# A transformer layer with mixture of experts: TensorE sums whole weighted rows of V in four PSUM banks shared by the two token tiles

## The chip, the cores and the metric

One NeuronCore of a Trainium2 chip runs the whole kernel; the other cores are idle. The metric is the device time in microseconds from launch to end. TensorE multiplies matrices into PSUM, VectorE and ScalarE work elementwise, GpSimd (POOL in the profile) issues the indirect gathers, SyncE (SP) the plain DMAs. PSUM has eight banks of 512 fp32 columns on 128 partitions.

## The reference

256 tokens of width 2048 pass through one layer: a hybrid attention mixer (stick-breaking and compressed/selected/window attention) and then an expert stage. The change touches only the second. There each token chooses, for each of 8 heads, 16 out of 16384 experts. An expert is one row of a table U and one row of a table V, 2048 fp32 values each:

```python
def peer_ffn(h, w_query, sub_keys, expert_u, expert_v):
    def chunk(xc):
        ...
        best_s, best_pos = lax.top_k(cand_s, PEER_TOPK)
        expert_idx = jnp.take_along_axis(cand_i, best_pos, axis=-1)
        g = jax.nn.softmax(best_s, axis=-1)
        u = expert_u[expert_idx]
        vv = expert_v[expert_idx]
        act = jax.nn.gelu(jnp.einsum('chkd,cd->chk', u, xc, preferred_element_type=jnp.float32))
        return jnp.einsum('chk,chkd->cd', (g * act).astype(vv.dtype), vv)
```

So for each token, 128 rows of U give 128 dot products, and the sum of 128 weighted rows of V is added to the residual x.

## The kernel before

The first 535 us or so hold norms, the input projection, attention and the output projection. The expert stage follows. It works in **picks**: tokens lie on the 128 partitions, in two tiles `t` of 128 tokens, and pick m (of 256 = 2 tiles x 8 heads x 16) fetches, for each of the tile's 128 tokens, its own row. One indirect DMA brings 128 rows of 8 KB, 1 MB.

All engines follow one loop over m from 0 to 275, written out. In step m, GpSimd issues the gather of row U(m) (L421) and, from m = 20 on (`LAG`), that of V(m-20) (L426). Both go to one ring of six buffers of 2048 columns (`ring`, `RING = 6`) in the order of issue: first twenty rows of U, then U and V in turn, and at the end twenty rows of V alone, V(236) to V(255). While the rows alternate, the rows of V use three of the six slots. `ring_free` (L406) makes GpSimd wait until the slot's former row is used up, by the counts `dotted` (rows of U), `added` and `pe_added` (rows of V).

In step m, VectorE makes the dot product of U(m) with the normalised tokens (L1084, 2048 columns), then a piece of the top-16 search of the next head (`head_part`, L1025 to L1080), and then the weighted addition of its half of V(m-20): columns 1024 to 2047 are multiplied by the pick's weight and added straight into the residual `X` (L1102). At the first pick of each head it computes the head's 16 weights (L1091). ScalarE makes from each weight a diagonal matrix (`pick_diag`, L616), up to four of which exist (`DIAGS`), so a diagonal waits for the matmuls of four picks earlier.

TensorE has the other half: its `pick_add` (L1443) multiplies the diagonal with columns 0 to 1023 of V(m-20), two matmuls of 512 columns, and accumulates over the tile's 128 picks in PSUM: tile 0 in banks 0 and 1, tile 1 in banks 2 and 3 (`psf[:, t * V_PE + c ...]`). Banks 4 to 7 serve the query projection, whose last three chunks run beside the picks: in the first eight steps of each of the first three heads TensorE has a `gemm_step` (L1156, 12 matmuls) ahead of its pick, with VectorE's `lo` and ScalarE's `hi_steps` preparing the weights. When a tile's 128 picks are in PSUM, VectorE's `tile_out` (L1104) adds the two banks to `X` (L1108); SyncE stores tile 0 (L343) and the two halves of tile 1 (L345, L347).

Of the kernel before, what the change touches and what calls it, by code (L numbers as in the profile page):

```python
# [7 lines left out]
ALU = mybir.AluOpType  # L8
# [8 lines left out]
D = 2048  # L17
TT = T // P
# [13 lines left out]
TOPK = 16  # L32
# [53 lines left out]
PICKS = HEADS * TOPK  # L86
# [2 lines left out]
RING = 6  # L89
LAG = 20  # L90
STEPS = PICKS + LAG
V_PE = 1024
DIAGS = 4


# [5 lines left out]
def v_place(m):  # L101

    return m + min(PICKS, m + LAG + 1)


def v_before(g):

    return sum(v_place(m) < g for m in range(PICKS))
# [12 lines left out]
def layer(nc, x, norm1_g, w_in, cmp_pe, cmp_k_w1, cmp_k_w2, cmp_v_w1, cmp_v_w2, q_norm_g, k_norm_g,  # L121
          rel_bias_table, sb_out_g, nsa_out_g, w_out, norm2_g, peer_w_query, peer_sub_keys,
          peer_expert_u, peer_expert_v, onehot, out):
    with ExitStack() as ctx:
# [5 lines left out]
        def sem(name):  # L130
            if name not in sems:
                sems[name] = ctx.enter_context(nc.semaphore(name))
            return sems[name]
# [16 lines left out]
        pick_w = sb("pick_w", [P, PICKS])  # L150
        exp_sum = sb("exp_sum", [P, HEADS])
        diag = sb("diag", [P, DIAGS, P])
        small = sb("small", [P, 320])
        ps = ctx.enter_context(nc.psum_tensor("ps", [P, 8, 512], F32))
        psf = ps[:, :, :].rearrange("p b n -> p (b n)")
# [108 lines left out]
        cmp_used = sem("cmp_used")  # L264
        out_stored = sem("out_stored")
        gathered = [sem(f"gathered{i}") for i in range(RING)]
        head_step, dotted, added, pe_added = sem("head_step"), sem("dotted"), sem("added"), sem("pe_added")

        def row_here(eng, g):

            eng.wait_ge(gathered[g % RING], 16 * (g // RING + 1))
            return ring[g % RING]
# [13 lines left out]
        @block.sync  # L286
        def _(sp):
            def load(slot, src, shape=None):
                dst = raw[:, slot, :]
                if shape:  # L290
                    dst = dst[:, 0:shape[0] * shape[1]].rearrange("p (a b) -> p a b", a=shape[0])
                sp.dma_start(dst, src).then_inc(raw_loaded[slot], 16)

            def chunk(src_k, c, signal, first):


                for s in range(STEPS_PER_CHUNK):
                    if first is not None or s >= RAW:
                        sp.wait_ge(signal, (0 if first is None else first) + s - (RAW if first is None else 0) + 1)
                    load(s % RAW, src_k[:, 2 * s:2 * s + 2, bass.ds(c * CHUNK, CHUNK)], (2, CHUNK))  # L300

            for t in range(TT):
                sp.dma_start(X[:, t, :], x_rows[:, t, :]).then_inc(sem(f"x_loaded{t}"), 16)
            for src, row, n in ((norm1_g[0], G_NORM1, 16), (norm2_g[0], G_NORM2, 16), (sb_out_g[0], G_MIX, 8),
                                (nsa_out_g[0], G_MIX + 8, 8), (q_norm_g[0], G_Q, 1), (k_norm_g[0], G_K, 1)):
                sp.dma_start(gain_rows[row:row + n, :], src.rearrange("(a n) -> a n", n=P)).then_inc(sem("gains_loaded"), 16)
            sp.dma_start(gain_rows[G_PE:G_ALL, :], cmp_pe[0]).then_inc(sem("gains_loaded"), 16)
            sp.dma_start(TABLE, rel_bias_table).then_inc(sem("table_loaded"), 16)
            sp.dma_start(ONEHOT, onehot).then_inc(sem("table_loaded"), 16)
            sp.dma_start(W_TAIL, win_k[:, :, COL_GATE:IN_COLS]).then_inc(sem("tail_loaded"), 16)  # L310
            for v, w2 in enumerate((cmp_k_w2, cmp_v_w2)):
                sp.dma_start(W2S[:, 2 * v:2 * v + 2, :], w2[0].rearrange("(f p) n -> p f n", p=P)).then_inc(sem("w2_loaded"), 16)

            chunk(win_k, 0, split_done, None)

            with sp.Fori(1, W_IN_CHUNKS) as c:
                chunk(win_k, c, split_done, c * STEPS_PER_CHUNK - RAW)

            for s in range(CMP_STEPS):
                if s < RAW:  # L320
                    sp.wait_ge(split_done, SP_TAIL - RAW + s + 1)
                else:
                    sp.wait_ge(cmp_used, s - RAW + 1)
                w1 = (cmp_k_w1, cmp_v_w1)[s * 2 // CMP_STEPS][0].rearrange("(l p) n -> p l n", p=P)
                l = CMP_L * (s % (CMP_STEPS // 2))
                load(s % RAW, w1[:, l:l + CMP_L, :], (CMP_L, CMP_HIDDEN))
            for s in range(RAW):
                sp.wait_ge(cmp_used, CMP_STEPS - RAW + s + 1)
                load(s, wout_k[:, 2 * s:2 * s + 2, 0:CHUNK], (2, CHUNK))
            for s in range(RAW, STEPS_PER_CHUNK):  # L330
                sp.wait_ge(split_done, SP_OUT + s - RAW + 1)
                load(s % RAW, wout_k[:, 2 * s:2 * s + 2, 0:CHUNK], (2, CHUNK))
            sp.wait_ge(sem("nsa_out"), 1)
            sp.dma_start(SK, peer_sub_keys[0].rearrange("h s n d -> n (h s) d")).then_inc(sem("keys_loaded"), 16)
            sp.dma_start(gain_row2, norm2_g.broadcast_to([P, D])).then_inc(sem("gain_row_loaded"), 16)
            with sp.Fori(1, W_CHUNKS) as c:
                chunk(wout_k, c, split_done, c * STEPS_PER_CHUNK + SP_OUT - RAW)
            with sp.Fori(0, W_CHUNKS) as c:
                chunk(wq_k, c, split_done, c * STEPS_PER_CHUNK + SP_QUERY - RAW)

            sp.wait_ge(sem("out_ready"), 1)
            sp.wait_ge(added, PICKS // 2)
            sp.dma_start(out_rows[:, 0, :], X[:, 0, :]).then_inc(out_stored, 16)  # L343
            sp.wait_ge(added, PICKS)
            sp.dma_start(out_rows[:, 1, V_PE:D], X[:, 1, V_PE:D]).then_inc(out_stored, 16)  # L345
            sp.wait_ge(sem("out_ready"), 2)
            sp.dma_start(out_rows[:, 1, 0:V_PE], X[:, 1, 0:V_PE]).then_inc(out_stored, 16)  # L347
            sp.wait_ge(out_stored, 16 * 3)


# [1 line left out]
        def _(pool):  # L352
# [53 lines left out]
            def ring_free(g):  # L406

                n = g - RING + 1
                if n - v_before(n) > 0:
                    pool.wait_ge(dotted, n - v_before(n))  # L410
                if v_before(n) > 0:
                    pool.wait_ge(added, v_before(n))
                    pool.wait_ge(pe_added, v_before(n))

            for m in range(STEPS):
# [220 lines left out]
        def _(dve):  # L636
# [454 lines left out]
                dve.scalar_tensor_tensor(out=pick_w[:, v], in0=pick_exp[:, v], scalar=exp_sum[:, n:n + 1], in1=pick_act[:, v],  # L1091
                                         op0=ALU.mult, op1=ALU.mult).then_inc(sem("head_weighted"), 1)

            def pick_add(m):
                t = m // (PICKS // TT)
                row = row_here(dve, v_place(m))
                if m % TOPK == 0:
                    dve.wait_ge(sem("head_weighted"), m // TOPK + 1)
                if m:
                    dve.wait_ge(added, m)  # L1100
                v = X[:, t, V_PE:D]
                dve.scalar_tensor_tensor(out=v, in0=row[:, V_PE:D], scalar=pick_w[:, m:m + 1], in1=v, op0=ALU.mult, op1=ALU.add).then_inc(added, 1)  # L1102

            def tile_out(t):  # L1104

                dve.wait_ge(pe_added, (t + 1) * PICKS // TT)
                v = X[:, t, 0:V_PE]
                dve.tensor_tensor(v, v, psf[:, t * V_PE:(t + 1) * V_PE], ALU.add).then_inc(sem("out_ready"), 1)  # L1108

            for s in range(SPLIT, STEPS_PER_CHUNK):  # L1110
                lo(s % RAW, SP_QUERY + s)
# [6 lines left out]
            for m in range(STEPS):  # L1118
                n, k = divmod(m, TOPK)
                if n + 1 < W_CHUNKS:  # L1120
                    c = n + 1
                    if k < STEPS_PER_CHUNK:
                        lo(k % RAW, SP_QUERY + c * STEPS_PER_CHUNK + k)
                    if k == 9:
                        to_q(c)
                    if k == 14:
                        scores_out(c)
                if m < PICKS:
                    pick_dot_of(m)
                if n + 1 < HEADS and k < 10:  # L1130
                    head_part(n + 1, k)
                if m >= LAG:
                    if (m - LAG) % TOPK == 0:
                        j = (m - LAG) // TOPK
                        dve.wait_ge(sem("head_exp"), j + 1)
                        dve.reciprocal(exp_sum[:, j:j + 1], exp_sum[:, j:j + 1]).then_inc(sem("exp_inverse"), 1)
                        head_weights(j)
                    pick_add(m - LAG)
                if m == PICKS // TT + LAG + 2:
                    tile_out(0)  # L1140
            tile_out(1)

# [2 lines left out]
        def _(pe):  # L1145
# [297 lines left out]
            def pick_add(m):  # L1443

                t, k = divmod(m, PICKS // TT)
                row = row_here(pe, v_place(m))
                pe.wait_ge(sem("diag_made"), m + 1)
                for c in range(0, V_PE, 512):
                    ins = pe.matmul(psf[:, t * V_PE + c:t * V_PE + c + 512], diag[:, m % DIAGS, :], row[:, c:c + 512],  # L1449
                                    start=k == 0, stop=k == PICKS // TT - 1)  # L1450
                ins.then_inc(pe_added, 1)

# [43 lines left out]
```

## Time and profile before

| what | before |
|---|---|
| median of 3 runs | 1861.89 us (1859.4 to 1862.16) |
| the profiled execution, its own time | 1861.74 us |
| its span, first to last instruction | 1860.0 us |
| mean granted TensorE clock | 0.831 |
| TensorE matmul, weight load busy | 1284.4, 691.6 us |
| VectorE busy | 1343.8 us |
| ScalarE, GpSimd busy | 377.0, 821.0 us |
| DMA | 634.38 MB, mean 341 GB/s |

The profile is one execution. A group by line gives the busy time, the mean duration of one instruction and the idle time ahead of it on its engine. A matmul of fp32 data is recorded as two passes, so the 512 matmuls of `pick_add` are 1024 records. The granted clock is a share of TensorE's full 2.4 GHz; its lower level is 1.2 GHz (0.5).

### The profile page before, as it was taken

The page shows a single profiled execution, that of the slowest core. Times are in us where ns is not written, and L with a number is a line of the kernel's source. Part 1 is how long each engine was busy: PE and PEld are TensorE (multiplying, and loading weights), DVE is VectorE, ACT ScalarE, POOL GpSimd, SP SyncE. Part 2 cuts the span into 40 slices and gives each one's busy share as a digit, 9 for nine tenths or more (in the row PEclk, how much of TensorE's full clock was granted, in tenths as well). Part 3 has the DMA queues.
Part 4 walks back from the last instruction along what each step waited for, and adds up shares of the span by engine and source line. Part 5 has one row for each costly group of instructions (what it writes and reads, how often), then busy time and mean ns, then how long its engine had stood idle before and what let it go on. Part 6 is the DMA issues. An engine that isn't in the chain of part 4 may idle for free.

```text
span 1860.0 us, 12632 instructions
## 1 busy us (share of the span) xinstructions
PE 1284.4 (69%) x3739; PEld 691.6 (37%) x3739; DVE 1343.8 (72%) x1811; ACT 377.0 (20%) x642; POOL 821.0 (44%) x546
## 2 busy tenths in 40 slices
PE   7999999899755777555566555555655556555667
PEld 6888787778644444111121111111111111111122
DVE  5444555455669989878787877878788787877765
ACT  4333441534411212011110101011010101101001
POOL 1000000000034455666665656666566566656564
PEclk9999999889887989787866878787677787777779
DMA  7786545145359999999999999999999999999998
GB/s 214 209 207 191 156 137 158 47 159 183 113 202 415 414 418 420 422 422 415 422 422 422 422 417 409 422 422 421 422 412 417 421 418 422 417 416 422 415 423 358
DMA packets 128478, 634.38 MB, mean 341 GB/s; under 512 B 13426, under 2 KB 22212, under 8 KB 62372
## 3 DMA queue, kind: packets, MB, share of 16 engines
q0 software_dynamic: 74384, 538.74, 70.2%
q1 hardware_dynamic: 54036, 94.95, 16.6%
q8 instruction: 26, 0.43, 0.1%
q14 instruction: 32, 0.26, 0.0%
HBM read 631.29 MB, written 2.36 MB: 341 GB/s over the span
## 4 chain that ended last, share of the span: by engine, by line
DMA 40%; PE 33%; DVE 9%; POOL 8%; issue 7%; ACT 2%; POOLq 0%; SPq 0%; DVEq 0%; ACTq 0%
DMA big<-in_peer_expert_v,pick_row 23%; DMA big<-in_peer_expert_u,pick_row 16%; PE ps L1449 9%; POOL big L426 6%; PE ps L1165 6%; PE ps L1167 6%; PE ps L1166 6%; DVE big L1084 4%; POOL big L421 2%; DVE split_lo L653 1%; PE ps L1232 1%; DMA raw<-in_peer_w_query 1%; DVE ht L681 1%; PE ps L1152 1%; DMA big<-in_x 0%
## 5 line engine op out<-in xcount | busy, mean ns | idle before, releaser
L1449 PE MATMUL ps<-big,diag 128*128 128x512 f32 x1024 | 708.3, 830 | 486.1 <-DMA big<-in_peer_expert_v,pick_row 437.2
L1084 DVE CUSTOM_DVE_ANT_0 big<-big 128x2048 f32<-128x2048 f32 x256 | 586.4, 2292 | 210.4 <-DMA big<-in_peer_expert_u,pick_row 209.1
L426 POOL DMA_INDIRECT big<-in_peer_expert_v,pick_row x256 | 451.4, 1763 | 387.5 <-PE ps L1449 291.4
L1449 PEld LDWEIGHTS ps<-big,diag 128*128 128x128 f32 x1024 | 226.1, 243 | 957.1 <-DMA big<-in_peer_expert_v,pick_row 714.8
L421 POOL DMA_INDIRECT big<-in_peer_expert_u,pick_row x256 | 347.1, 1356 | 171.3 <-issue 71.6
L1102 DVE SCALAR_TENSOR_TENSOR big<-big,pick_w 128x1024 f32<-128x1024 f32 x256 | 327.4, 1279 | 46.8 <-DMA big<-in_peer_expert_v,pick_row 45.3
L653 DVE TENSOR_TENSOR split_lo<-raw,split_hi 128x1024 fp32r<-128x1024 f32 x152 | 185.8, 1223 | 169.7 <-ACT split_hi L450 139.4
L1165 PE MATMUL ps<-split_hi,ht 128*128 128x512 f32 x608 | 247.2, 407 | 48.4 <-DVE split_lo L653 48.4
L616 ACT ACTIVATE diag<-ident,pick_w 128x128 f32<-128x128 f32 x256 | 95.4, 395 | 803.0 <-PE ps L1449 489.2
L1166 PE MATMUL ps<-split_lo,ht 128*128 128x512 f32 x608 | 241.1, 397 | 0.0
L1167 PE MATMUL ps<-split_hi,ht 128*128 128x512 f32 x608 | 240.8, 396 | 0.0
L450 ACT ACTIVATE split_hi<-raw 128x1024 fp32r<-128x1024 f32 x130 | 137.5, 1060 | 240.3 <-PE ps L1167 224.4
L375 POOL TENSOR_TENSOR small<-small 128x2 f32<-128x2 f32 (+3 forms) x7 | 9.9, 1411 | 330.9 <-DVE small L734 137.5
L1165 PEld LDWEIGHTS ps<-split_hi,ht 128*128 128x128 f32 x608 | 116.3, 191 | 96.3 <-DVE split_lo L653 59.5
L1167 PEld LDWEIGHTS ps<-split_hi,ht 128*128 128x128 f32 x608 | 116.3, 191 | 25.9
L1166 PEld LDWEIGHTS ps<-split_lo,ht 128*128 128x128 f32 x608 | 116.4, 192 | 20.5 <-issue 0.5
L389 POOL DMA_DIRECT2D big<-bias_dram x8 | 4.3, 540 | 105.2 <-DVE split_lo L653 105.2
L607 ACT ACTIVATE pick_act<-pick_dot 128x16 f32<-128x16 f32 x16 | 3.4, 215 | 164.0 <-DVE pick_dot L1084 164.0
L681 DVE SCALAR_TENSOR_TENSOR ht<-ps,gain_cols,ht 128x256 fp32r<-128x256 f32 x48 | 19.8, 476 | 18.7 <-ACT ht L464 18.7
L497 ACT ACTIVATE split_hi<-raw 128x1024 fp32r<-128x1024 f32 x22 | 23.3, 1060 | 36.1 <-PE ps L1167 36.1
L1232 PE MATMUL ps<-raw,big 128*64 128x256 f32 x128 | 28.5, 381 | 0.1
L1152 PE MATMUL ps<-ident,big 128*128 128x128 f32 x96 | 16.0, 341 | 10.1 <-ACT big L475 10.1
(193 smaller groups left out, 699.4 us busy)
## 6 DMA issues: line engine op xcount, KB each, us to landing
raw<-in_w_in SPq DMA_DIRECT2D x88, 512.0 KB, 3.6
raw<-in_w_out SPq DMA_DIRECT2D x32, 512.0 KB, 4.3
raw<-in_peer_w_query SPq DMA_DIRECT2D x32, 512.0 KB, 11.2
raw<-in_cmp_k_w SPq DMA_DIRECT2D x8, 512.0 KB, 3.9
raw<-in_cmp_v_w SPq DMA_DIRECT2D x8, 512.0 KB, 4.2
big<-in_peer_expert_u,pick_row POOLq DMA_INDIRECT x256, 11.5
big<-in_peer_expert_v,pick_row POOLq DMA_INDIRECT x256, 11.4
big<-in_x SPq DMA_DIRECT2D x2, 1024.0 KB, 6.1
```

Of the source, the lines that this page charges most:

```text
L421: pool.indirect_dma_start(ring[g % RING], None, u_table, bass.IndirectOffsetOnAxis(pick_row[:, m:m + 1], 0)).then_inc(gathered[g % RING], 16)
L426: pool.indirect_dma_start(ring[g % RING], None, v_table, bass.IndirectOffsetOnAxis(pick_row[:, m - LAG:m - LAG + 1], 0)).then_inc(gathered ...
L450: act.activation(split_hi[:, s % SPLIT, :], raw[:, s % RAW, :], ACT.Copy).then_inc(hi_done, 1)
L616: act.activation(diag[:, m % DIAGS, :], ident[:, :], ACT.Copy, scale=pick_w[:, m:m + 1]).then_inc(sem("diag_made"), 1)
L653: dve.tensor_tensor(split_lo[:, slot % SPLIT, 0:width], raw[:, slot, 0:width], split_hi[:, slot % SPLIT, 0:width].bitcast(F32), ALU.subtra ...
L1084: dve.tensor_tensor_reduce(row, row, XN[:, m // (PICKS // TT), :], 1.0, 0.0, ALU.mult, ALU.add, pick_dot[:, m:m + 1]).then_inc(dotted, 1)
L1102: dve.scalar_tensor_tensor(out=v, in0=row[:, V_PE:D], scalar=pick_w[:, m:m + 1], in1=v, op0=ALU.mult, op1=ALU.add).then_inc(added, 1)
L1165: pe.matmul(acc[t], h_h, w_h, start=k == 0, stop=False)
L1166: pe.matmul(acc[t], h_h, w_l, start=False, stop=False)
L1167: ins = pe.matmul(acc[t], h_l, w_h, start=False, stop=k == KC - 1)
L1232: ins = pe.matmul(ps[0:64, 7, v * CMP_HIDDEN:(v + 1) * CMP_HIDDEN], BLK[:, v, l, :], raw[:, g % RAW, j * CMP_HIDDEN:(j + 1) * CMP_HIDDEN], ...
L1449: ins = pe.matmul(psf[:, t * V_PE + c:t * V_PE + c + 512], diag[:, m % DIAGS, :], row[:, c:c + 512], start=k == 0, stop=k == PICKS // TT - 1)
```

## The change

TensorE now takes all four blocks of 512 columns of each weighted row of V, and VectorE's additions go, with the count `added` and all waits on it. One tile's sums need four banks, 0 to 3, and both tiles use the same ones. So VectorE's `tile_out(0)` empties them in two additions of 1024 columns, each counted in `out_ready`, and TensorE's first matmul of pick 128 waits for both. `tile_out(0)` stands one step earlier in VectorE's loop (m = 149, not 150). SyncE stores tile 0 when both additions are done, and each half of tile 1 after its addition.

```diff
-V_PE = 1024
+OUT_CUT = 1024
...
-            sp.wait_ge(sem("out_ready"), 1)
-            sp.wait_ge(added, PICKS // 2)
+            sp.wait_ge(sem("out_ready"), 2)
             sp.dma_start(out_rows[:, 0, :], X[:, 0, :]).then_inc(out_stored, 16)
-            sp.wait_ge(added, PICKS)
-            sp.dma_start(out_rows[:, 1, V_PE:D], X[:, 1, V_PE:D]).then_inc(out_stored, 16)
-            sp.wait_ge(sem("out_ready"), 2)
-            sp.dma_start(out_rows[:, 1, 0:V_PE], X[:, 1, 0:V_PE]).then_inc(out_stored, 16)
+            sp.wait_ge(sem("out_ready"), 3)
+            sp.dma_start(out_rows[:, 1, 0:OUT_CUT], X[:, 1, 0:OUT_CUT]).then_inc(out_stored, 16)
+            sp.wait_ge(sem("out_ready"), 4)
+            sp.dma_start(out_rows[:, 1, OUT_CUT:D], X[:, 1, OUT_CUT:D]).then_inc(out_stored, 16)
...
                 if v_before(n) > 0:
-                    pool.wait_ge(added, v_before(n))
                     pool.wait_ge(pe_added, v_before(n))
...
-            def pick_add(m):
-                t = m // (PICKS // TT)
-                row = row_here(dve, v_place(m))
...
-                v = X[:, t, V_PE:D]
-                dve.scalar_tensor_tensor(out=v, in0=row[:, V_PE:D], scalar=pick_w[:, m:m + 1], in1=v, op0=ALU.mult, op1=ALU.add).then_inc(added, 1)
-
             def tile_out(t):

                 dve.wait_ge(pe_added, (t + 1) * PICKS // TT)
-                v = X[:, t, 0:V_PE]
-                dve.tensor_tensor(v, v, psf[:, t * V_PE:(t + 1) * V_PE], ALU.add).then_inc(sem("out_ready"), 1)
+                for c in (0, OUT_CUT):
+                    v = X[:, t, c:c + OUT_CUT]
+                    dve.tensor_tensor(v, v, psf[:, c:c + OUT_CUT], ALU.add).then_inc(sem("out_ready"), 1)
...
-                    pick_add(m - LAG)
-                if m == PICKS // TT + LAG + 2:
+                if m == PICKS // TT + LAG + 1:
                     tile_out(0)
...
                 pe.wait_ge(sem("diag_made"), m + 1)
-                for c in range(0, V_PE, 512):
-                    ins = pe.matmul(psf[:, t * V_PE + c:t * V_PE + c + 512], diag[:, m % DIAGS, :], row[:, c:c + 512],
+                if k == 0 and t:
+                    pe.wait_ge(sem("out_ready"), 2 * t)
+                for c in range(0, D, 512):
+                    ins = pe.matmul(psf[:, c:c + 512], diag[:, m % DIAGS, :], row[:, c:c + 512],
                                     start=k == 0, stop=k == PICKS // TT - 1)
                 ins.then_inc(pe_added, 1)
```

TensorE around the tile boundary, before: picks 127, 128 and 129 (`gathered5`, `gathered1` and `gathered3` are their ring slots), two matmuls each.

```order
L1449 MATMUL ps<-big,diag 128x512 [waits diag_made,gathered5]
L1449 MATMUL ps<-big,diag 128x512
L1449 MATMUL ps<-big,diag 128x512 [waits diag_made,gathered1]
L1449 MATMUL ps<-big,diag 128x512
L1449 MATMUL ps<-big,diag 128x512 [waits diag_made,gathered3]
```

The same place after the change (L1439 is the same matmul in the new file):

```order
L1439 MATMUL ps<-big,diag 128x512 [waits diag_made,gathered5]
L1439 MATMUL ps<-big,diag 128x512 x3
L1439 MATMUL ps<-big,diag 128x512 [waits out_ready,diag_made,gathered1]
L1439 MATMUL ps<-big,diag 128x512 x3
L1439 MATMUL ps<-big,diag 128x512 [waits diag_made,gathered3]
```

Each pick has four matmuls instead of two, and pick 128 waits for `out_ready` too.

VectorE at the same place, before (steps 149 and 150; L1084 is the dot product, L1050 to L1058 the head's search, L1102 the weighted addition, L1108 `tile_out`):

```order
L1084 ISA big,pick_dot<-big 128x2048 [waits gathered2]
L1084 ISA pick_dot 128x1
L1050 MAX big<-big 128x8 [waits head_step]
L1052 MAX_INDEX big<-big 128x8 [waits head_step]
L1053 MATCH_REPLACE big<-big 128x256
L1102 SCALAR_TENSOR_TENSOR big<-big,pick_w 128x1024 [waits added,gathered3]
L1084 ISA big,pick_dot<-big 128x2048 [waits gathered4]
L1084 ISA pick_dot 128x1
L1056 MAX big<-big 128x8 [waits head_step]
L1058 MAX_INDEX big<-big 128x8 [waits head_step]
L1102 SCALAR_TENSOR_TENSOR big<-big,pick_w 128x1024 [waits added,gathered5]
L1108 TENSOR_TENSOR big<-big,ps 128x1024 [waits pe_added]
```

VectorE after the change (L1082 is the dot product, L1048 to L1051 the search, L1097 `tile_out`):

```order
L1082 ISA big,pick_dot<-big 128x2048 [waits gathered2]
L1082 ISA pick_dot 128x1
L1048 MAX big<-big 128x8 [waits head_step]
L1050 MAX_INDEX big<-big 128x8 [waits head_step]
L1051 MATCH_REPLACE big<-big 128x256
L1097 TENSOR_TENSOR big<-big,ps 128x1024 [waits pe_added]
L1097 TENSOR_TENSOR big<-big,ps 128x1024
L1082 ISA big,pick_dot<-big 128x2048 [waits gathered4]
```

The weighted additions are gone, and the two additions out of PSUM stand behind the dot product and the search of step 149.

## Rows read from the trace of the kernel before

**Rows 1.** Busy time by stretch, then the GB/s of the page's 40 slices.

```profile
core 0: us, PE busy (x) PEld busy (x) DVE busy (x) ACT busy (x) POOL busy (x), PEclk, DMA share, GB/s
600.00:1800.00 1200.00, 717.72 (x1176) 254.22 (x1176) 968.20 (x1253) 144.18 (x323) 732.64 (x473) 0.77 1.01 419
1806.80:1854.00 47.20, 38.26 (x79) 13.36 (x78) 24.77 (x22) 6.50 (x17) 25.06 (x15) 1.00 0.94 391
...
GB/s 214 209 207 191 156 137 158 47 159 183 113 202 415 414 418 420 422 422 415 422 422 422 422 417 409 422 422 421 422 412 417 421 418 422 417 416 422 415 423 358
```

**Rows 2.** The page's costliest groups: out<-in xcount | busy us, mean ns | idle before, releaser.

```profile
L1449 PE MATMUL ps<-big,diag 128*128 128x512 f32 x1024 | 708.3, 830 | 486.1 <-DMA big<-in_peer_expert_v,pick_row 437.2
...
L426 POOL DMA_INDIRECT big<-in_peer_expert_v,pick_row x256 | 451.4, 1763 | 387.5 <-PE ps L1449 291.4
...
L1102 DVE SCALAR_TENSOR_TENSOR big<-big,pick_w 128x1024 f32<-128x1024 f32 x256 | 327.4, 1279 | 46.8 <-DMA big<-in_peer_expert_v,pick_row 45.3
...
L616 ACT ACTIVATE diag<-ident,pick_w 128x128 f32<-128x128 f32 x256 | 95.4, 395 | 803.0 <-PE ps L1449 489.2
```

**Rows 3.** Timeline, two picks of the steady stretch: start us, us, engine, line, operation.

```profile
1308.38 3.78 PE L1449 MATMUL ps<-big,diag 128*128 128x512 f32 x4 [1.19 <-DMA big<-in_peer_expert_v,pick_row]
...
1312.96 0.99 POOL L426 DMA_INDIRECT big<-in_peer_expert_v,pick_row  x1 [2.50 <-PE ps L1449]
...
1313.35 1.98 PE L1449 MATMUL ps<-big,diag 128*128 128x512 f32 x4 [1.18 <-DMA big<-in_peer_expert_v,pick_row]
```

**Rows 4.** Timeline, last stretch with rows of V alone: TensorE (PE) and its weight loads (PEld).

```profile
1804.11 6.96 PE L1449 MATMUL ps<-big,diag 128*128 128x512 f32 x12 [2.38 <-DMA big<-in_peer_expert_v,pick_row]
...
1811.57 1.98 PE L1449 MATMUL ps<-big,diag 128*128 128x512 f32 x4 [0.50 <-DMA big<-in_peer_expert_v,pick_row]
...
1812.11 0.19 PEld L1449 LDWEIGHTS ps<-big,diag 128*128 128x128 f32 x1 [0.24 <-issue]
...
1812.54 0.19 PEld L1449 LDWEIGHTS ps<-big,diag 128*128 128x128 f32 x1 [0.24 <-issue]
...
1853.74 1.98 PE L1449 MATMUL ps<-big,diag 128*128 128x512 f32 x4 [0.46 <-DMA big<-in_peer_expert_v,pick_row]
```

**Rows 5.** Timeline around the tile boundary: pick 128 starts at 1266.52 (TensorE).

```profile
1266.52 5.78 PE L1449 MATMUL ps<-big,diag 128*128 128x512 f32 x7 [3.28 <-ACT diag L616]
...
1267.69 2.29 DVE L1084 CUSTOM_DVE_ANT_0 big<-big 128x2048 f32<-128x2048 f32 x1 [0.38 <-DMA big<-in_peer_expert_u,pick_row]
...
1271.07 0.94 POOL L426 DMA_INDIRECT big<-in_peer_expert_v,pick_row  x1 [2.94 <-PE ps L1449]
...
1271.16 1.28 DVE L1102 SCALAR_TENSOR_TENSOR big<-big,pick_w 128x1024 f32<-128x1024 f32 x1
...
1278.19 0.37 SPq L343 DMA_DIRECT2D out<-big  x1
...
1280.15 1.98 PE L1449 MATMUL ps<-big,diag 128*128 128x512 f32 x4 [1.52 <-DMA big<-in_peer_expert_v,pick_row]
...
1287.51 3.78 PE L1449 MATMUL ps<-big,diag 128*128 128x512 f32 x4 [5.38 <-DMA big<-in_peer_expert_v,pick_row]
```

**Rows 6.** Timeline, the first gather of all, into an empty queue.

```profile
536.99 1.10 POOL L421 DMA_INDIRECT big<-in_peer_expert_u,pick_row  x1 [50.78 <-DVE pick_row L1080]
...
542.72 2.29 DVE L1084 CUSTOM_DVE_ANT_0 big<-big 128x2048 f32<-128x2048 f32 x1 [3.24 <-DMA big<-in_peer_expert_u,pick_row]
```

**Rows 7.** Timeline, picks beside steps of the query projection (L1165).

```profile
628.88 1.88 PE L1449 MATMUL ps<-big,diag 128*128 128x512 f32 x4
...
634.28 1.88 PE L1449 MATMUL ps<-big,diag 128*128 128x512 f32 x4
...
691.48 1.98 PE L1449 MATMUL ps<-big,diag 128*128 128x512 f32 x4 [0.89 <-DMA big<-in_peer_expert_v,pick_row]
...
693.94 0.50 PE L1165 MATMUL ps<-split_hi,ht 128*128 128x512 f32 x1 [0.47 <-DVE split_lo L653]
...
697.91 1.98 PE L1449 MATMUL ps<-big,diag 128*128 128x512 f32 x4 [0.96 <-DMA big<-in_peer_expert_v,pick_row]
```

**Rows 8.** Timeline, VectorE's last addition.

```profile
1855.76 1.22 DVE L1108 TENSOR_TENSOR big<-big,ps 128x1024 f32<-128x1024 f32 x1 [0.76 <-PE ps L1449]
```

More of the change, by code:

```diff
@@ L266, in layer @@
         gathered = [sem(f"gathered{i}") for i in range(RING)]
-        head_step, dotted, added, pe_added = sem("head_step"), sem("dotted"), sem("added"), sem("pe_added")
+        head_step, dotted, pe_added = sem("head_step"), sem("dotted"), sem("pe_added")
         def row_here(eng, g):
@@ L1092, in head_weights @@
                                          op0=ALU.mult, op1=ALU.mult).then_inc(sem("head_weighted"), 1)
-            def pick_add(m):
-                t = m // (PICKS // TT)
-                row = row_here(dve, v_place(m))
[L1097 to L1100, printed above, removed]
-                v = X[:, t, V_PE:D]
-                dve.scalar_tensor_tensor(out=v, in0=row[:, V_PE:D], scalar=pick_w[:, m:m + 1], in1=v, op0=ALU.mult, op1=ALU.add).then_inc(added, 1)
             def tile_out(t):
                 dve.wait_ge(pe_added, (t + 1) * PICKS // TT)
-                v = X[:, t, 0:V_PE]
-                dve.tensor_tensor(v, v, psf[:, t * V_PE:(t + 1) * V_PE], ALU.add).then_inc(sem("out_ready"), 1)
+                for c in (0, OUT_CUT):
+                    v = X[:, t, c:c + OUT_CUT]
+                    dve.tensor_tensor(v, v, psf[:, c:c + OUT_CUT], ALU.add).then_inc(sem("out_ready"), 1)
             for s in range(SPLIT, STEPS_PER_CHUNK):
```

## The prediction

> **What bounds the kernel now.** I read the stages first [rows 1]. From 600 to 1800 us, where the 512 gathers of expert rows run, the 16 DMA engines show a busy share of 1.01 and move 419 GB/s, while TensorE is busy 718 of 1200 us (60%) and VectorE 968 (81%). So the transfers set the pace there, and neither compute engine does. In 1806.8 to 1854 us TensorE is busy 38.3 of 47.2 us, its granted clock is 1.00 instead of 0.77, and the DMA share is still 0.94. That is the last stretch: the 20 picks of V that are left once every row of U is in. The change puts its weight on TensorE, so these two stretches have to be judged apart.
>
> The groups by line [rows 2] say what a pick costs. TensorE's 256 weighted rows are 512 matmuls, each recorded as two passes of 128x512 (1024 records); VectorE's half is 256 operations of 1279 ns, 327.4 us in all. POOL waited 291.4 us before its V gathers for exactly those matmuls: a ring slot comes free late. That wait looks like a cost, but the DMA was full meanwhile, so it is a queue being refilled and not lost time.
>
> The timeline of the steady stretch [rows 3] shows the beat. A pick starts at 1308.38 and the next at 1313.35: 4.97 us for a row of U and a row of V, 2.485 us each. The four passes take 3.78 us at the lower level of TensorE's clock and 1.98 us at the upper one. Even after the slow pick, POOL re-issues at 1312.96 and nothing is late. The timeline of the last stretch [rows 4] is the important view: picks come 2.485 us apart (1811.57, then 20 picks from 1804.11 to 1853.74 at 49.63/20 = 2.48), each is served in 1.98 us, and the weight loads inside one pick are 0.43 us apart (1812.11, 1812.54). TensorE has 0.5 us to spare per pick there.
>
> **The change, part by part.** Profiled execution: 1861.74 us, with a span of 1860.0; the median of the three runs, 1861.89, is within 0.2 us of it, so one sum serves both.
>
> (a) *VectorE's 256 additions go* (L1102, 327.4 us busy). In the steady stretch they lie under the transfers and VectorE idles before its dot products for rows of U, so I take 0. Ends: 0 and the gain of the second rival below.
>
> (b) *TensorE does four matmuls per pick, not two*: 8 passes. At the upper clock 7 more starts at 0.43 us after the first: 8 x 0.43 = 3.44 us per pick when picks follow each other, or 1.98 + 4 x 0.43 = 3.70 us from first start to last end. At the lower clock all doubles: 3.78 + 4 x 0.86 = 7.2 us.
> In the steady stretch the beat is 4.97 us. 3.70 fits, and it is no later than the 3.78 us after which slots are freed today without harm [rows 3]. 7.2 us does not fit: but TensorE would then never be idle, and without a break it runs at the upper clock in these rows (three picks in a row from 1804.11, 12 passes in 6.96 us, begin low and end high [rows 4]). So I take 0 for the steady stretch, with ends 0 and +15 us (at each of some 13 heads TensorE idles longer, 3.28 us before 1266.52 [rows 5], and starts low: a backlog of 7.2 - 4.97 = 2.2 us, half of it lost).
>
> (c) *The last stretch becomes TensorE's.* From v(235) at 1804.11 on, rows land every 2.485 us and TensorE needs 3.44. Twenty intervals now last 20 x 3.44 = 68.8 us instead of 49.6: **+19.2 us**. The ring cannot help: once TensorE is slower than the rows, the rows wait in the slots. The last pick itself is 4 passes longer, **+1.7 us**.
> At that place the Trainium skill speaks for the change. "TensorE: Matmul & The Clock Gate", section "Back-to-back issue gap", gives about 131 ns as the sustained spacing of 512-column matmuls. Taken with four array passes per fp32 matmul ("FP8 and Floating Point Precision" says so), a pick would be an estimated 16 x 131 = 2.1 us, under 2.485, and (c) would be near 0. The rows say 0.43 us for a recorded pass in a run of twelve, so I keep 3.44.
>
> (d) *Emptying between the tiles, a new wait.* Before, tile 0's sums had banks of their own. Now pick 128's first matmul waits for two VectorE additions of tile 0, which stand in VectorE's program behind the dot product of pick 149 (the order of instructions above). By the rows [rows 5] pick 128 began at 1266.52; that dot product started at 1267.69, the head's search after it was through at 1271.16, and there the two additions of about 1.22 us begin: TensorE starts at 1271.16 + 2.45 + 0.05 = 1273.65, 7.1 us later. Behind it on TensorE stand picks 129 and 130; their slots and 128's are all three V slots of the ring, and POOL, which issues in order, stands before the gather of v(131) with the rows of U behind it. Before, v(131) was issued at 1271.07, when 128 was done. After ten idle microseconds the clock is low: 128 takes 5 to 7.2 us, so v(131) is issued at about 1279 to 1281. A gather into an empty queue lands 5.7 us after its issue (536.99 to 542.72, [rows 6]): 1285 to 1287, against 1280.15 before [rows 5], +5 to +7. But before, the 1 MB store of tile 0 (issued at 1278.19) came on top of a full queue, and pick 132 followed only at 1287.51, 7.36 us after 131 instead of 4.97: 2.4 us lost. Now the store is issued at about 1273.7 and falls into the hole. Net **+3.5 us**; ends 0 (the queue had enough in it) and +8.
>
> (e) *The chunks of the query projection beside the picks.* Twelve of the picks have a projection step in front of them on TensorE: 12 matmuls from 693.94 until the idle time before the pick at 697.91 begins, 697.91 - 0.96 = 696.95, so 3.0 us, of which 0.2 is the last one's drain: 2.8 us [rows 7]. With 3.44 that is 6.2 us. The later eight have a beat of 697.91 - 691.48 = 6.43 us: it fits. The first four have one of 634.28 - 628.88 = 5.40: 0.8 us short each, 3.2 us in all, part of which the queue absorbs. **+2 us**; ends 0 and +12 x 1.72 = 20.6, of which I hold no more than 6 likely.
>
> (f) *The end.* After the last matmul VectorE added one half (1855.76, 1.22 us [rows 8]) and the last store followed. Now it adds two, the first store running under the second addition: **+1.2 us**. ScalarE still makes one diagonal per pick (395 ns [rows 2]), up to three picks ahead; hidden. POOL issues the same gathers; its wait on VectorE's count goes, 15.4 us in all and under full DMA: 0.
>
> Sum: (c) 19.2 + 1.7, (d) 3.5, (e) 2, (f) 1.2 make 27.6, rounded 28: 1861.9 + 28 = **1890 us**, slower by 1.5%.
>
> **The rivals.**
> 1. *The clock falls in the steady stretch.* At the upper level TensorE would be idle 4.97 - 3.70 = 1.3 us in each beat. Today, with 3 us idle per beat, it keeps falling (0.77 on average). If it falls after as well, picks of 7.2 us alternate with picks of 3.7; the slow one's backlog of 2.2 us holds up a V slot, and now and then the queue runs dry. At 0.1 to 0.2 us per pick over 215 picks this is +22 to +43: 1912 to 1933. Against it: a beat of 6.4 us with only about 1.4 us idle in it was served at the upper clock throughout 691 to 698 [rows 7], and the last stretch with 0.5 us idle was at 1.00 [rows 1]. Chance 0.14.
> 2. *Not slower: VectorE's going frees the gathers.* If the additions today slow POOL's descriptor work, the beat of 4.97 us shrinks. About 236 beats would have to win back 28 us: from 0.12 us per beat on, the kernel is no slower; at 0.2 us it is 1861.9 + 28 - 47 = 1843. The Trainium skill has such a rule: "SBUF — State Buffer", section "Who interferes with whom", says a VectorE instruction with two SBUF inputs contends with a GpSimd instruction that reads SBUF. Against it: 0.12 us per beat means 429 GB/s, and in no fortieth of the span are more than 423 moved [rows 1]; at a DMA share of 1.01 an earlier issue only lengthens the queue. Chance 0.03.
> 3. *The last stretch stays the DMA's* (passes nearer than 0.31 us, as by the page in (c)): only (d), (e) and 1 to 2 us of end are left, 1861.9 + 8 = 1870. Against it the 0.43 us of [rows 4]. Chance 0.03.
>
> That the change is not what it says I rule out by the order: four matmuls to a pick, no addition on VectorE.
>
> **How the numbers follow.** My forecast has the remaining 0.80. Its own ends: 19.2 + 1.7 + 1.2 = 22.1 is nearly fixed (less 2 if (a) gains a little), giving 1882 low; with (d) 8, (e) 6 and a few microseconds of (b), 1905. To hold the time 8 times in 10 with the unknown of rival 1, the range is 1880 to 1912. A difference of 0.2% (3.7 us) is about what a measurement of this kernel can tell from none. Only rival 2 ends at or below it: faster 0.02, same 0.01, slower 0.97.
>
> **What would show it.** In the changed profile: from the last row of U on, TensorE's pick groups 3.44 us apart with no idle time, at clock 1.00, and the DMA share well under 0.94; the span from v(235)'s to v(255)'s start near 69 us (right), near 50 (rival 3). A hole of 7 to 10 us in TensorE before pick 128, ended by VectorE's addition, and a dip of the DMA share just after. The steady beat unchanged at 4.97 us with the granted clock up to 0.9 or more; a clock of 0.8 or less with DMA share below 1.0 would be rival 1, a beat below 4.9 rival 2. I am wrong if the last stretch grows by less than 15 us, or if over 15 us are lost between 700 and 1250.

## The result

The changed kernel takes **1890.06 us** (median of 4 runs, 1886.75 to 1892.41) against 1860.86 us before. The ratio is 1.0156, with a 95% interval of 1.0135 to 1.0177. The forecast was 1890. Timed once more beside the experiments it came to 1885.85 us against 1860.49, ratio 1.0140 [1.0124, 1.0155], so the change costs 25 to 29 us: two measurements of the same two kernels differ by 4 us.

The profiled execution of the changed kernel took 1892.03 us, with a span of 1890.1. Its page's groups that answer to [rows 2]:

```profile
L1439 PE MATMUL ps<-big,diag 128*128 128x512 f32 x2048 | 958.9, 615 | 275.6 <-DMA big<-in_peer_expert_v,pick_row 236.4
...
L424 POOL DMA_INDIRECT big<-in_peer_expert_v,pick_row x256 | 281.2, 1098 | 670.1 <-PE ps L1439 590.4
...
L1097 DVE TENSOR_TENSOR big<-big,ps 128x1024 f32<-128x1024 f32 x4 | 4.7, 1215 | 72.1 <-PE ps L1439 72.1
```

Twice the records, but a mean of 615 instead of 830 ns: TensorE now mostly runs at its upper clock. POOL's wait for TensorE has doubled, from 291.4 to 590.4 us, and as before that wait alone says nothing of the time. VectorE's 72.1 us of waiting are the whole last stretch: it has nothing left to do there. The busy time by stretch, as in [rows 1]:

```profile
core 0: us, PE busy (x) PEld busy (x) DVE busy (x) ACT busy (x) POOL busy (x), PEclk, DMA share, GB/s
600.00:1800.00 1200.00, 926.66 (x2099) 387.14 (x2098) 674.22 (x1013) 143.98 (x322) 498.25 (x470) 0.98 1.01 416
...
1815.00:1880.00 65.00, 65.00 (x153) 28.69 (x152) 0.00 (x0) 6.82 (x17) 14.06 (x15) 1.00 0.76 281
```

The granted clock went from 0.77 to 0.98 and the transfers still fill their engines up to 1800 us (419 GB/s before, 416 now). In the last stretch TensorE is busy for 65.00 of 65.00 us, and the DMA share has fallen from 0.94 to 0.76: the bound has changed hands.

The steady beat, in the timeline of the changed kernel, against [rows 3]:

```profile
1305.98 3.70 PE L1439 MATMUL ps<-big,diag 128*128 128x512 f32 x8 [1.19 <-DMA big<-in_peer_expert_v,pick_row]
...
1310.45 1.08 POOL L424 DMA_INDIRECT big<-in_peer_expert_v,pick_row  x1 [2.63 <-PE ps L1439]
...
1310.93 3.70 PE L1439 MATMUL ps<-big,diag 128*128 128x512 f32 x8 [1.26 <-DMA big<-in_peer_expert_v,pick_row]
```

Eight passes in 3.70 us, 4.95 us apart, and TensorE still waits 1.26 us for the row. To see where the 30 us went, I cut each profiled execution at VectorE's dot products (L1084, L1082 now) of picks 0, 48, 144, 160 and 255, whose starts follow the landing of the rows of U. Executions differ by up to 7 us before the first of them (535.9 to 542.7 us), whatever the kernel, so only what follows is compared:

| us between the starts | 0 to 48, projection beside | 48 to 144 | 144 to 160, tile boundary | 160 to 255 | 255 to the end | sum |
|---|---|---|---|---|---|---|
| before | 218.8 | 481.3 | 82.9 | 475.9 | 58.4 | 1317.3 |
| changed | 223.2 | 482.1 | 87.0 | 475.8 | 80.5 | 1348.7 |
| changed, timed again | 221.9 | 483.5 | 87.6 | 473.3 | 80.5 | 1346.8 |
| additions of VectorE left out | 219.0 | 479.6 | 82.9 | 474.0 | 60.6 | 1316.1 |
| tile 1 in banks of its own | 221.9 | 480.1 | 83.0 | 474.8 | 80.5 | 1340.3 |
| last 20 picks halved | 223.4 | 482.0 | 88.0 | 473.6 | 59.4 | 1326.4 |
| three quarters on TensorE | 218.4 | 487.2 | 84.9 | 477.2 | 64.0 | 1331.7 |
| three quarters and filler | 219.5 | 483.6 | 82.3 | 476.3 | 63.2 | 1325.0 |
| own banks, last 20 halved | 223.6 | 481.1 | 82.4 | 475.2 | 58.4 | 1320.7 |
| and first 28 halved | 218.9 | 479.5 | 83.2 | 476.0 | 58.5 | 1316.1 |

Between the two profiles of the changed kernel such a stretch differs by up to 2.5 us, and a profiled execution lies up to 4 us from the median of its kernel. In eight of the nine other rows the sum also lies further above that of the kernel before than the median does (31.4 us against 29.2 for the changed kernel, 29.5 against 25.4 for it timed again, 14.4 against 8.7 for three quarters on TensorE). Why is open; the kernel before was profiled only once. So a stretch says where time is lost, and a whole sum is good to a few microseconds. Of the changed kernel's 31.4 us, 22.1 lie in the last stretch, 4.1 at the tile boundary, 4.4 beside the projection and 0.7 in the two steady stretches.

### The profile page after: what moved, and what is told of

Read it like the earlier page. It is cut to its first block, busy times and chain, and to the rows that moved or that the text cites. A ratio compares the mean times of both kernels' runs of the same rounds, so it can differ in the third digit from the quotient of the medians.

```text
span 1890.1 us, 14155 instructions
## 1 busy us (share of the span) xinstructions
PE 1528.7 (81%) x4763; PEld 843.8 (45%) x4763; DVE 1028.9 (54%) x1557; ACT 377.5 (20%) x642; POOL 572.7 (30%) x546
## 4 chain that ended last, share of the span: by engine, by line
PE 44%; DMA 39%; DVE 9%; issue 4%; ACT 2%; POOL 2%; POOLq 0%; DVEq 0%; SPq 0%; ACTq 0%
DMA big<-in_peer_expert_v,pick_row 29%; PE ps L1439 20%; DMA big<-in_peer_expert_u,pick_row 10%; PE ps L1153 6%; PE ps L1155 6%; PE ps L1154 6%; DVE big L1082 4%; POOL big L424 1%; PE ps L1220 1%; DVE split_lo L651 1%; DMA raw<-in_peer_w_query 1%; PE ps L1140 1%; DVE ht L679 1%; DMA big<-in_x 0%; PE ps L1390 0%
## 5 line engine op out<-in xcount | busy, mean ns | idle before, releaser
L1439 PE MATMUL ps<-big,diag 128*128 128x512 f32 x2048 | 958.9, 615 | 275.6 <-DMA big<-in_peer_expert_v,pick_row 236.4
L1082 DVE CUSTOM_DVE_ANT_0 big<-big 128x2048 f32<-128x2048 f32 x256 | 586.3, 2291 | 529.3 <-DMA big<-in_peer_expert_u,pick_row 529.3
L1439 PEld LDWEIGHTS ps<-big,diag 128*128 128x128 f32 x2048 | 380.6, 194 | 844.7 <-issue 444.2
L424 POOL DMA_INDIRECT big<-in_peer_expert_v,pick_row x256 | 281.2, 1098 | 670.1 <-PE ps L1439 590.4
L419 POOL DMA_INDIRECT big<-in_peer_expert_u,pick_row x256 | 269.1, 1051 | 161.9 <-issue 74.1
L1097 DVE TENSOR_TENSOR big<-big,ps 128x1024 f32<-128x1024 f32 x4 | 4.7, 1215 | 72.1 <-PE ps L1439 72.1
```

The lines of the kernel that those rows point to most:

```text
L419: pool.indirect_dma_start(ring[g % RING], None, u_table, bass.IndirectOffsetOnAxis(pick_row[:, m:m + 1], 0)).then_inc(gathered[g % RING], 16)
L424: pool.indirect_dma_start(ring[g % RING], None, v_table, bass.IndirectOffsetOnAxis(pick_row[:, m - LAG:m - LAG + 1], 0)).then_inc(gathered ...
L1082: dve.tensor_tensor_reduce(row, row, XN[:, m // (PICKS // TT), :], 1.0, 0.0, ALU.mult, ALU.add, pick_dot[:, m:m + 1]).then_inc(dotted, 1)
L1439: ins = pe.matmul(psf[:, c:c + 512], diag[:, m % DIAGS, :], row[:, c:c + 512], start=k == 0, stop=k == PICKS // TT - 1)
```

## The experiments

**The last 20 picks halved again** (the run on which the main term hangs). VectorE adds columns 1024 to 2047 for picks 236 to 255, and TensorE does two matmuls there:

```diff
+def halved(m):
+    return m >= PICKS - LAG
...
-                for c in range(0, D, 512):
+                for c in range(0, OUT_CUT if halved(m) else D, 512):
...
+                    if halved(m - LAG):
+                        pick_add(m - LAG)
```

> The changed kernel, but for the last 20 picks (rows of V alone) VectorE again adds columns 1024 to 2047 and TensorE does two matmuls; the upper half of tile 1 is emptied from PSUM at pick 238, off the end. My theory (the last stretch became TensorE's, 19.0 + 1.7 + 1.2 us): all of these come back, 21 to 22 us less than the changed kernel, 1867 to 1870 us. If the loss lies in the steady stretch instead (rival 1): at most 5 us less, 1885 or more.

Measured: 1867.33 us, ratio to before 1.0034 [1.0021, 1.0047]. The last stretch is back at 59.4 us from 80.5. Its end in the timeline (L1479 is the matmul, L1117 the emptying):

```profile
1859.90 1.98 PE L1479 MATMUL ps<-big,diag 128*128 128x512 f32 x4 [0.50 <-DMA big<-in_peer_expert_v,pick_row]
...
1862.34 1.98 PE L1479 MATMUL ps<-big,diag 128*128 128x512 f32 x4 [0.45 <-DMA big<-in_peer_expert_v,pick_row]
...
1864.36 1.22 DVE L1117 TENSOR_TENSOR big<-big,ps 128x1024 f32<-128x1024 f32 x1 [0.76 <-PE ps L1479]
```

Picks are 2.44 us apart and wait for the rows again, although the 236 before them are whole on TensorE. So the change's main cost is these 20 picks and not the 236. The time lies in the expected 1867 to 1870 us.

**Tile 1 in banks 4 to 7.** The projection has left these banks by then, so the emptying of tile 0 blocks nobody:

```diff
-                if k == 0 and t:
-                    pe.wait_ge(sem("out_ready"), 2 * t)
...
-                    ins = pe.matmul(psf[:, c:c + 512], diag[:, m % DIAGS, :], row[:, c:c + 512],
+                    ins = pe.matmul(psf[:, t * D + c:t * D + c + 512], diag[:, m % DIAGS, :], row[:, c:c + 512],
```

> The changed kernel with tile 1's sums in banks 4 to 7, so that no matmul waits for the emptying. If the hole of 9.7 us in TensorE before pick 128 costs what the two traces show net of the store (my theory): 4 us less than the changed kernel, 1884 to 1888 us. If the queue absorbed the hole and the 4 us came from elsewhere: no difference, 1888 to 1892. If the whole hole was lost: 9 to 10 less, 1880.

Measured: 1885.10 us, ratio 1.0135 [1.0114, 1.0156]. The interval overlaps those of the changed kernel, so the time alone doesn't decide; the stretch around the boundary does, with 83.0 us against 87.0 and 87.6. In its timeline:

```profile
1267.81 12.32 PE L1437 MATMUL ps<-big,diag 128*128 128x512 f32 x24 [2.59 <-ACT diag L614]
...
1272.42 2.34 DVE L1097 TENSOR_TENSOR big<-big,ps 128x1024 f32<-128x1024 f32 x2
```

TensorE starts pick 128 after an ordinary wait for its diagonal, and VectorE empties tile 0 beside it. The steady stretches, with the same four matmuls per pick, cost nothing (954.9 us in all, 957.2 before). The measured times show what the banks are worth in another pair: with the last 20 picks halved in both, the ratio is 1.0034 [1.0021, 1.0047] with shared banks and 1.0008 [0.9996, 1.0019] with banks of their own.

**Both edits together, and the first 28 picks halved too.** The second of the two runs changes one line of the first, `return m >= PICKS - LAG or m < 28`.

> The two edits together: tile 1 in banks 4 to 7, and the last 20 picks halved between TensorE and VectorE. If their gains add (22.7 and 5 us under the changed kernel's 1890): 1862 to 1864 us, and what is left over the kernel before is the loss beside the projection, 2 to 4 us. If one only moves the other's wait: 1867.

> As the run with both edits, and the first 28 picks, those beside the projection, are halved too. My theory (e): TensorE short of time beside the projection steps made the rows some 4 us late there, so 2 to 4 us less than with both edits alone, 1858 to 1861 us, level with or just under the kernel before. If the lateness there has another cause (VectorE, the transfers): no difference, 1862 to 1864.

Measured: 1862.10 us, ratio 1.0008 [0.9996, 1.0019]; and 1856.53 us, ratio 0.9985 [0.9974, 0.9997]. The gains add. Beside the projection 223.6 us become 218.9, which is what the kernel before has, and the median falls by 5.6 us, more than the 2 to 4 expected, to 1.5 us under the expected range. The last of these kernels is the only one that does the whole computation and comes out under the kernel before, by 0.15%. Its interval ends at 0.9997, and its stretches are shorter by only 1.2 us of the 4, so where such a gain would come from isn't shown.

**VectorE's additions left out of the kernel before.** The call of VectorE's `pick_add` goes, and the waits on `added` with it, so columns 1024 to 2047 are left out of the sum.

> The kernel before without VectorE's weighted additions: columns 1024 to 2047 of the rows of V are left out of the sum, TensorE still does its half. If the additions cost nothing because the transfers cover them (my theory, term (a)): the time of before, 1858 to 1862 us, at most some 2 us gained where the picks begin. If VectorE's going frees the gathers (rival 2): the beat of 4.97 us shrinks by 0.05 us or more, so 12 us or more over 236 beats, 1849 us or less. In both cases POOL's busy time falls from 821 us if VectorE is what lengthens its records, and stays near it if late slots or the full queue are.

Measured: 1859.18 us against 1861.66, ratio 0.9986 [0.9973, 0.9999]. Rival 2 asked for 12 us or more. POOL's busy time went from 821.0 to 724.1 us, and the groups of the gathers show where:

```profile
L424 POOL DMA_INDIRECT big<-in_peer_expert_v,pick_row x256 | 444.8, 1737 | 482.7 <-PE ps L1436 433.3
...
L419 POOL DMA_INDIRECT big<-in_peer_expert_u,pick_row x256 | 256.9, 1003 | 170.7 <-issue 71.9
```

The issues for U are recorded with 1003 ns where the page before had 1356; those for V hardly change (1737 for 1763). So POOL's records do get shorter when VectorE's additions go, and it buys 2.5 us in all (0.2 to 5 by the interval), because the transfers are the bound. In the changed kernel the V issues shrink too, to 1098 ns, and it is slower: the length of these records says nothing of the time. It goes with what VectorE does beside them. From 700 to 1800 us the V gathers that lie beside no dot product take 938 ns here and 939 in the changed kernel. The others take 1869 and 1131: here a V gather runs beside a dot product for 0.97 us on average, in the changed kernel, where slots come free later, for 0.29.

**Three quarters on TensorE.** One number in the kernel before, an intermediate size with no wait at the boundary:

```diff
-V_PE = 1024
+V_PE = 1536
```

> The kernel before with TensorE on 1536 columns of each row and VectorE on 512: six passes per pick, 6 x 0.43 = 2.58 us against rows every 2.485 us in the last stretch. My theory: there 20 x 0.1 = 1.9 us more, the last pick 0.86 and its emptying 0.6 us longer, no wait between the tiles (they have banks of their own), and 0 to 2 us beside the projection: 1863 to 1867 us. If loss goes with TensorE's columns in the steady stretch, it is half of the whole change's: 1875. The granted clock should lie between 0.77 and 0.98 from 600 to 1800 us.

Measured: 1870.31 us, ratio 1.0060 [1.0041, 1.0079]. **This expectation missed** by 3 us and more. The steady stretches, where I had expected nothing, take 487.2 and 477.2 us, 7.2 more in all, worse than with all four blocks; the last stretch is 5.6 us longer where 3.4 were expected. The timeline behind a head boundary shows how:

```profile
1102.66 7.96 PE L1449 MATMUL ps<-big,diag 128*128 128x512 f32 x12 [3.69 <-ACT diag L616]
...
1108.85 3.02 POOL L426 DMA_INDIRECT big<-in_peer_expert_v,pick_row  x1 [5.12 <-PE ps L1449]
...
1120.07 2.29 DVE L1084 CUSTOM_DVE_ANT_0 big<-big 128x2048 f32<-128x2048 f32 x1 [2.85 <-DMA big<-in_peer_expert_u,pick_row]
...
1124.62 4.67 PE L1449 MATMUL ps<-big,diag 128*128 128x512 f32 x6 [5.30 <-DMA big<-in_peer_expert_v,pick_row]
```

Two picks take 7.96 us where the upper clock needs 5.4; POOL waits 5.12 us for the slot; eleven microseconds later VectorE waits 2.85 us for a row of U, and TensorE has been idle for 5.30 us when the next row of V is there. This is the mechanism of my rival 1. A pick of six passes at the lower clock takes an estimated 6 x 0.86 = 5.2 us, more than the beat of 4.97. Of the 188 picks 48 to 235, 79 last more than a quarter longer than the 2.84 us of the upper clock (in the changed kernel 12 of 188, measured against its 3.70 us), and the granted clock from 600 to 1800 us was only 0.86:

```profile
core 0: us, PE busy (x) PEld busy (x) DVE busy (x) ACT busy (x) POOL busy (x), PEclk, DMA share, GB/s
...
600.00:1800.00 1200.00, 860.43 (x1618) 335.03 (x1619) 835.94 (x1236) 143.05 (x322) 624.21 (x469) 0.86 1.01 415
```

**The same with filler work.** To tell the clock from the columns, TensorE gets one more matmul after the pick has been counted as done:

```diff
                 ins.then_inc(pe_added, 1)
+                if 34 <= m < PICKS - LAG:
+                    for _ in range(1):
+                        pe.matmul(ps[:, 7, :], ident[:, :], XN[:, 0, 0:512], start=True, stop=True)
```

> TensorE on 1536 columns as in the run before, plus one matmul on constants into bank 7 after each of the picks 34 to 235, outside the sum and after the slot is released: TensorE is busy as long as in the changed kernel, but a slot is free after six passes. If the low clock cost the three-quarters kernel its extra time (slow picks of 5.2 us against a beat of 4.97): granted clock 0.95 or more from 600 to 1800 us and 6 to 9 us less than its 1870, 1861 to 1865 us. If the loss comes with the columns and not with the clock: 1869 to 1872.

Measured: 1866.07 us, ratio 1.0032 [1.0020, 1.0044]. Its windows answer to the ones above:

```profile
core 0: us, PE busy (x) PEld busy (x) DVE busy (x) ACT busy (x) POOL busy (x), PEclk, DMA share, GB/s
...
600.00:1800.00 1200.00, 911.10 (x2039) 377.31 (x2038) 840.61 (x1248) 144.24 (x323) 692.74 (x472) 0.97 1.01 418
```

The clock is at 0.97 and the steady stretches fall from 487.2 and 477.2 to 483.6 and 476.3 us, the boundary from 84.9 to 82.3: 7.1 us gained by giving TensorE useless work. Only 11 of the 188 picks are slow instead of 79. The median fell by only 4.2 us (the two intervals just touch), and the time is 1 us above the range I had named for the clock, though 3 us under the one for the columns. That the lower clock cost a good part of the 7 us is shown; how much of it, 4 us or all, is not.

**The changed kernel again.**

> The changed kernel as it is, for an interval beside the other runs on one chip: 1888 to 1892 us, ratio 1.0145 to 1.0165 to the kernel before, by every theory.

Measured: 1885.85 us, ratio 1.0140 [1.0124, 1.0155]. **This expectation missed** too, by 2 us in the time and just under its lower edge in the ratio.

## Why the prediction held, point by point

The main term, the wait between the tiles and the steady stretch were right; one step of (e) failed. That the first median fell on 1890.06 is in part luck: (d) and (e) together were 3 us too low, the stretches sum to 31.4 us and not 28, and the second measurement gave 25.4.

**(c) The last stretch: right, and to the microsecond.** Forecast 19.2 + 1.7, with 1.2 of (f) 22.1 us; the stretch from pick 255's dot product to the end grew from 58.4 to 80.5. From the start of v(235) to that of v(255) it is 68.77 us instead of 49.63, 19.1 more, and from there to the end 9.2 instead of 6.3. The timeline of the changed kernel, against [rows 4, 8]:

```profile
1812.08 72.37 PE L1439 MATMUL ps<-big,diag 128*128 128x512 f32 x168 [1.27 <-DMA big<-in_peer_expert_v,pick_row]
...
1816.56 0.94 POOL L424 DMA_INDIRECT big<-in_peer_expert_v,pick_row  x1 [2.63 <-PE ps L1439]
1819.99 0.94 POOL L424 DMA_INDIRECT big<-in_peer_expert_v,pick_row  x1 [2.50 <-PE ps L1439]
...
1884.49 2.35 DVE L1097 TENSOR_TENSOR big<-big,ps 128x1024 f32<-128x1024 f32 x2 [72.09 <-PE ps L1439]
1885.74 0.35 SPq L344 DMA_DIRECT2D out<-big  x1
1886.87 0.33 SPq L346 DMA_DIRECT2D out<-big  x1
```

Twenty-one picks, 168 passes, without a break in 72.37 us: 0.431 us per pass. POOL's issues are 3.43 us apart and each waits for TensorE. The Trainium skill gives about 131 ns as the sustained spacing of 512-column matmuls ("TensorE: Matmul & The Clock Gate", section "Back-to-back issue gap"). With four array passes per fp32 matmul, as in the prediction, that would be an estimated 0.26 us per recorded pass, and rival 3 would have come true. This run shows 0.431, and the measurement decides.

**(d) The wait between the tiles: right in kind, 0.6 us low.** Forecast 3.5, measured 4.1 (4.7 and 5.1 in the two other profiles with that wait, -0.5 to 0.3 in the three without it). Against [rows 5], with everything 3.9 us later at this point:

```profile
1264.11 3.70 PE L1439 MATMUL ps<-big,diag 128*128 128x512 f32 x8 [1.27 <-DMA big<-in_peer_expert_v,pick_row]
...
1275.02 2.34 DVE L1097 TENSOR_TENSOR big<-big,ps 128x1024 f32<-128x1024 f32 x2
...
1277.39 0.37 SPq L342 DMA_DIRECT2D out<-big  x1
1277.51 16.33 PE L1439 MATMUL ps<-big,diag 128*128 128x512 f32 x32 [9.70 <-DVE big L1097]
...
1284.31 0.94 POOL L424 DMA_INDIRECT big<-in_peer_expert_v,pick_row  x1 [13.26 <-DVE pick_dot L1082]
...
1293.53 2.29 DVE L1082 CUSTOM_DVE_ANT_0 big<-big 128x2048 f32<-128x2048 f32 x1 [9.00 <-DMA big<-in_peer_expert_u,pick_row]
```

The hole of 9.70 us ends with VectorE's second addition; v(131) is issued at 1284.31, which less the 3.9 us is 1280.4, inside the 1279 to 1281 worked out. The 13.26 us of POOL are put down to a dot product that was long done; it is pick 128 that released the slot. The transfers show the same loss, in the changed kernel:

```profile
core 0: us, PE busy (x) PEld busy (x) DVE busy (x) ACT busy (x) POOL busy (x), PEclk, DMA share, GB/s
1272.00:1282.00 10.00, 4.49 (x6) 1.94 (x7) 8.59 (x15) 0.00 (x0) 0.00 (x0) 0.50 0.92 383
1282.00:1292.00 10.00, 10.00 (x25) 4.47 (x24) 2.53 (x6) 1.20 (x3) 4.57 (x5) 0.99 0.61 222
```

The kernel before has DMA shares of 1.01 and 1.02 in these windows, so transfers worth 4 to 5 us are missing. Of a hole of almost 10 us no more are lost, because the queue still held gathers. The store was forecast to win back 2.4 us, as it now falls into the hole; pick 132 follows 131 after 5.80 us instead of 7.36, so it won back 1.6, and (d) came out higher.

**(e) Beside the projection: right in kind, mis-sized.** Forecast 2, measured 4.4 (3.1 to 4.8 in the other profiles with whole picks there, 0.1 with halved ones). The price was right, 6.2 us per pick and step, but I held that only the first four steps are short of time. The timeline:

```profile
692.96 3.60 PE L1439 MATMUL ps<-big,diag 128*128 128x512 f32 x8
...
699.15 3.60 PE L1439 MATMUL ps<-big,diag 128*128 128x512 f32 x8
...
705.38 3.67 PE L1439 MATMUL ps<-big,diag 128*128 128x512 f32 x8
...
731.90 3.70 PE L1439 MATMUL ps<-big,diag 128*128 128x512 f32 x8 [0.85 <-DMA big<-in_peer_expert_v,pick_row]
...
734.33 2.29 DVE L1082 CUSTOM_DVE_ANT_0 big<-big 128x2048 f32<-128x2048 f32 x1 [4.27 <-DMA big<-in_peer_expert_u,pick_row]
```

The picks are 6.19 and 6.23 us apart with nothing idle. The step that failed is that the later eight picks with a projection step fit into a beat of 6.43 us. That beat [rows 7] was one with weights for the projection among the transfers. The last four loads of weights are issued from 675.4 to 693.1 us, ahead of the steps that use them. Once they are in, the rows alone need 4.97 us (the kernel before started picks at 704.81 and 709.79), and TensorE still has steps left at 6.2. Between picks 40 and 43 the lag behind the kernel before grows by 3.0 us, and VectorE waits 4.27 us for a row.

**(a), (b) The additions gone, the steady stretch: right.** 0.7 us in 191 picks (-0.4 in the second profile of the changed kernel), and 2.5 us are all that leaving the additions out gave. That each of the two terms is 0, and not some 4 us against 4, is not shown: without the additions the two stretches took 953.6 us, with four matmuls as well 954.9 to 957.9.

**Rival 1** did not come true here and is real: at six passes per pick it cost 4 to 7 us. With eight, TensorE idled only 1.3 us per beat and the granted clock was 0.98, so the slow picks that the rival needs hardly occurred.

## What to carry to other kernels

A share of busy time is an average over stages: an engine at 60% in the long stage can have half a microsecond to spare in a short one, and 20 of 256 picks cost 22 of the 31 us here. Before moving work to the idle engine, find the stage where it has the least slack and leave the old split there; here the same four matmuls are free in the 208 picks between the projection and the last stretch, once the tiles have banks of their own (1856.53 us against 1860.49). And a wait between two engines that looks large (POOL's 291 us, then 590) cost nothing here while the queue it feeds was full.

## What the hardware did that I had not expected

- The granted clock of TensorE from 600 to 1800 us was 0.77, 0.86 and 0.98 with picks of 1.98, 2.84 and 3.70 us (at the upper level) in a beat of 4.97. The middle one was the slowest in the two steady stretches, 487.2 + 477.2 = 964.4 us against 957.2 and 957.9 for the other two, and a pick at the lower level (5.2 us, estimated) no longer fitted into the beat. With eight passes it fits still less, but there only 12 of 188 picks were slow. In the middle one, one useless matmul per pick gave most of it back.
- POOL's record of a gather of U took 1356 ns in the kernel before and 1003 without VectorE's additions. The Trainium skill says that a VectorE instruction with two inputs in SBUF contends with a GpSimd instruction that reads SBUF ("SBUF — State Buffer", section "Who interferes with whom"). The traces agree: from 700 to 1800 us of the run with filler, the 116 gathers of U with neither an addition nor a dot product beside them took 941 ns on average, the 67 with an addition alone 1196.
